# Hybrid RWKV-7 decoder step: part of a slot's gram products moved into the state chain of the slot before

## The chip, the cores and the metric

The kernel runs on one core of a Trainium2 chip. The metric is the device time of one launch in microseconds (us), smaller is better; each kernel is run several times and the median is given. TensorE (PE in the rows) multiplies matrices into PSUM, VectorE (DVE), ScalarE (ACT) and GpSimd (POOL) work on tiles, SyncE (SP) starts transfers. Each engine runs its own instructions in the order in which they are written and waits on semaphores that the others raise.

## What is computed

One layer of a decoder, with 512 prompt rows and 8 sample rows of width 1024, in float32. The part that the change touches is the RWKV-7 branch: 16 heads of size 64, each with a 64 x 64 state that every one of the 512 tokens updates.

```python
def rwkv7_recurrence(state0, r, w, k, v, kk, a):
    def step(S, inp):
        r_t, w_t, k_t, v_t, kk_t, a_t = inp
        sa = jnp.einsum('bhvk,bhk->bhv', S, kk_t)
        S = (S * w_t[:, :, None, :]
             - sa[..., None] * (kk_t * a_t)[:, :, None, :]
             + v_t[..., None] * k_t[:, :, None, :])
        y = jnp.einsum('bhvk,bhk->bhv', S, r_t)
        return S, y
    ...
```

Around it stand a combined input projection (`h @ w_in`, whose columns hold r, k, v, three low-rank inputs and the gates), small low-rank products for decay, rate and gate, a group norm of y, a bonus term, the output gate, a pooling branch, an output projection and a convolutional feed-forward block.

## The kernel before

Every large product is made of three products of split operands (`kstep`, L235): a float32 weight is split into a high part `Wh` (ScalarE) and a low part `Wl` (VectorE). One step of a projection takes one of the eight 128-row pieces of the contraction: six matmuls of 260 or 268 columns. Such a step is called a dense step here; `dense(n)` writes n of them in a row.

The recurrence is computed by chunks of 64 tokens (`NJ` = 8 chunks, `C` = 64). Two heads share the 128 partitions, so the 16 heads make eight passes of `slot(c)`, c = 0 to 7 (`KT` = 8); these are called slots. While slot c runs, the projections K, R and V of slot c + 1 are made by 24 dense steps (eight each, in this order, K and V into PSUM tile `PJ0`, R into `PJ1`), written in between the small matmuls of slot c. `nxt` says that there is a next slot, `prv` that there is one before. A slot on TensorE goes as follows.

- The gram products (L809, L812): for each chunk j the products of the two key-like tiles in `BK` with two 64-column tiles in `ARI`, 64 x 64 pieces of the array, 128 columns. Those of chunks 0 to 3 go into PSUM banks `B[0]` and `B[1]`, those of chunks 4 to 7 into `B[2]` and `B[3]`. VectorE copies each half out with a mask in two instructions (L1264, semaphore `gram_ev`) into `BP` and `KP`.
- The first pair of low-rank products for slot c + 1 (`lora`, L738 and L739), into `PJ1`; transposes of `BK` (`t_in`, L821 and L823) into `B[0]` and `B[1]`; the second lora pair; then the transposes of the masked gram (L830), which wait for the mask `mo0` that VectorE makes (L1267).
- Levels 1 to 5 of a triangular inverse (L855, L865, L889), with 3, 3, 2, 3 and 3 dense steps inside them and one more behind level 3 and level 5. TensorE alternates there with VectorE (`TT`, `XI`) and ScalarE (`TI`). Behind levels 1 and 2 the group norm of the slot before is prepared: `center` and `variance` (L786, L787) write `PJ1`, and VectorE takes the variance out with L1213 (`group_floor`, semaphore `lnv`). The R projection waits for `lnv` before its first step.
- The products that make the state chain ready (L905 to L940), with two dense steps in between.
- The chain, j = 1 to 7: two matmuls on the state (L947), whose result VectorE turns into the next state (L1324, semaphore `s`), and two for the output (L951). Behind each j stands one dense step, but at j = 3 the gate product of the next slot (`gate`, L703, into `PJ1`). VectorE does other work behind its chain steps: at j = 4 to 6 the three read-out steps of the slot before (`group`, L1248, L1251 and L1255, the last with the gate tile `G`).
- A transpose of the last state (L961) into `B[3]`, after ScalarE has copied the output `YF` (L1123) out of `B[2]` and `B[3]`; ScalarE then copies it to `WK`.

The gate tile `G` has two buffers. ScalarE fills one (L1050) after the gate product and after the read-out of the slot before the last has used it (`yg`, and `smp` for the samples).

The text calls VectorE's chain instruction S, numbered by the state that it makes (S6 is made at j = 5).

## Time and profile before

| | |
|---|---|
| median of 3 runs | 1125.6 us (1125.36 to 1127.3) |
| span of the profiled execution, first to last instruction | 1123.1 us |
| TensorE busy | 1078.1 us, 96% |
| VectorE busy | 711.7 us, 63% |
| ScalarE busy | 493.9 us, 44% |
| mean granted clock of TensorE | 0.992 of full |
| slots 0 to 7 | 75 to 464 us of the span |

The span is the profiled execution's own time on the engines; the time of a run also holds what lies around it. In a row of the timeline the first number is the start in us from the span's start, the second how long the row lasted (several instructions of one kind on one engine are merged into one row, with their count at the end), and the brackets at the end tell how long the engine had been idle and who ended that. Ends of matmuls are modelled, and a next matmul often starts before the modelled end; distances between starts are therefore the better measure.

### The profile page before, as it was taken

To read this page: it belongs to the slowest core of one execution; us is meant where nothing else is said; L and a number is where in the kernel's file an instruction comes from. 1 tells how busy PE (TensorE), PEld (TensorE's weight loads), DVE (VectorE), ACT (ScalarE), POOL (GpSimd) and SP (SyncE) were. 2 spreads that over 40 slices of the span, in tenths; PEclk is the share of its full clock that TensorE was granted. 3 is DMA by queue.
4 is the path that set the end of the run, shared out by engine and by line. 5 is a ranking of instruction groups with operands and counts; after the bars stand their busy time and mean duration, and the time that the engine had idled before them with its cause. 6 is when DMAs were issued, how large, how long until landed. Compare 5 with 4: busy or idle time off the path is not lost.

```text
span 1123.1 us, 35037 instructions
## 1 busy us (share of the span) xinstructions
PE 1078.1 (96%) x15522; PEld 1014.0 (90%) x15522; DVE 711.7 (63%) x1164; ACT 493.9 (44%) x814; POOL 86.5 (8%) x144
## 2 busy tenths in 40 slices
PE   4889999999999999999999999999999999999996
PEld 3878888888888888899999999999999999999996
DVE  5566677686776765469915566777776677722236
ACT  1465354463644534353333343665544545422221
POOL 0002203031130302000000000000000000000000
PEclk9899999999999999999999999999999999999998
DMA  9720202112020302189886642142323333262221
GB/s 324 228 78 5 65 4 65 41 27 65 4 65 7 97 4 60 40 245 237 251 233 184 225 132 92 55 130 84 110 79 95 93 95 95 84 185 85 85 61 76
DMA packets 188271, 117.69 MB, mean 105 GB/s; under 512 B 6709, under 2 KB 180427, under 8 KB 187986
## 3 DMA queue, kind: packets, MB, share of 16 engines
q1 hardware_dynamic: 158341, 100.63, 30.3%
q10 hardware_dynamic: 29788, 14.90, 4.9%
q8 instruction: 122, 2.00, 0.7%
q14 instruction: 20, 0.16, 0.0%
HBM read 108.39 MB, written 7.31 MB: 103 GB/s over the span
## 4 chain that ended last, share of the span: by engine, by line
PE 55%; DVE 2%; ACT 0%; issue 0%; DVEq 0%; ACTq 0%
PE PJ L235 34%; PE BB L235 10%; PE PJ L1718 4%; PE PJ L227 2%; PE BB L1630 1%; PE BB L227 1%; DVE XP L2350 0%; DVE XP L2347 0%; PE BB L1825 0%; PE BB L1614 0%; PE BB L1711 0%; PE BB L1834 0%; PE BB L1637 0%; ACT HR L2004 0%; PE PJ L1730 0%
## 5 line engine op out<-in xcount | busy, mean ns | idle before, releaser
L235 PE MATMUL PJ<-Hh,Wh 128*128 128x260 f32 (+1 forms) x1152 | 249.1, 297 | 3.1 <-DVE Hl L514 2.9
L235 PE MATMUL PJ<-Hl,Wh 128*128 128x260 f32 (+1 forms) x1152 | 233.7, 284 | 0.0
L235 PE MATMUL PJ<-Hh,Wl 128*128 128x260 f32 (+1 forms) x1152 | 232.7, 283 | 0.0
L235 PEld LDWEIGHTS PJ<-Hh,Wh 128*128 128x128 f32 x1152 | 177.1, 189 | 16.5 <-issue 8.3
L2153 DVE TENSOR_TENSOR Wl<-RAW,Wh 128x1024 fp32r<-128x1024 f32 (+2 forms) x101 | 117.0, 1160 | 100.8 <-ACT Wh L1886 97.6
L235 PEld LDWEIGHTS PJ<-Hh,Wl 128*128 128x128 f32 x1152 | 179.4, 189 | 0.0
L235 PEld LDWEIGHTS PJ<-Hl,Wh 128*128 128x128 f32 x1152 | 178.9, 189 | 0.0
L1886 ACT ACTIVATE Wh<-RAW 128x1024 fp32r<-128x1024 f32 (+2 forms) x101 | 101.8, 1008 | 159.0 <-PE PJ L235 130.8
L1401 POOL TENSOR_TENSOR MO<-BP,CST 128x512 f32<-128x512 f32 x40 | 62.1, 1559 | 293.1 <-DVE KP L1264 243.1
L2532 DVE SCALAR_TENSOR_TENSOR ACC<-ACC,CP 128x512 f32<-128x512 f32 x88 | 66.1, 751 | 24.3 <-ACT ACC L2101 22.7
L235 PE MATMUL BB<-Hh,Wh 128*128 128x260 f32 x352 | 71.5, 284 | 0.3 <-PEq L241 0.3
L235 PE MATMUL BB<-Hl,Wh 128*128 128x260 f32 x352 | 71.1, 283 | 0.0
L235 PE MATMUL BB<-Hh,Wl 128*128 128x260 f32 x352 | 70.8, 283 | 0.0
L235 PE MATMUL PJ<-SFh,Wh 128*128 128x256 f32 (+1 forms) x308 | 63.6, 288 | 0.0
L235 PE MATMUL PJ<-SFl,Wh 128*128 128x256 f32 (+1 forms) x308 | 62.4, 284 | 0.0
L235 PE MATMUL PJ<-SFh,Wl 128*128 128x256 f32 (+1 forms) x308 | 61.8, 282 | 0.0
L235 PEld LDWEIGHTS BB<-Hh,Wh 128*128 128x128 f32 x352 | 54.3, 188 | 1.2 <-issue 1.2
L235 PEld LDWEIGHTS BB<-Hl,Wh 128*128 128x128 f32 x352 | 54.5, 189 | 0.0
L235 PEld LDWEIGHTS BB<-Hh,Wl 128*128 128x128 f32 x352 | 54.4, 188 | 0.0
L2620 POOL COPY UO<-ACC 128x10 f32 x44 | 7.1, 194 | 538.3 <-DVE ACC L2542 538.3
L235 PEld LDWEIGHTS PJ<-SFl,Wh 128*128 128x128 f32 x308 | 48.0, 189 | 0.0
L235 PEld LDWEIGHTS PJ<-SFh,Wh 128*128 128x128 f32 x308 | 47.6, 189 | 0.2
(423 smaller groups left out, 2154.3 us busy)
## 6 DMA issues: line engine op xcount, KB each, us to landing
RAW<-in_w_in_dram SPq DMA_DIRECT2D x46, 512.0 KB, 5.0
RAW<-in_ffn_up_dram SPq DMA_DIRECT2D x44, 512.0 KB, 3.9
AD<-in_ada_w_dram ACTq DMA_DIRECT2D x21, 512.0 KB, 6.4
RAW<-in_ffn_down_dram SPq DMA_DIRECT2D x16, 512.0 KB, 4.0
AW<-in_ada_w_dram SPq DMA_DIRECT2D x2, 2048.0 KB, 14.1
RAW<-in_w_branch_rwkv_dram SPq DMA_DIRECT2D x8, 512.0 KB, 4.1
RAW<-in_w_out_dram SPq DMA_DIRECT2D x8, 512.0 KB, 4.1
RAW<-in_ada_w_dram ACTq DMA_DIRECT2D x7, 512.0 KB, 4.9
```

What stands on the lines that cost most here:

```text
L227: mm = pe.matmul(out, w[:, slot, kw, :], x[:, kx, c0:c0 + n], start=first and w is Wh and x is xh, stop=last and w is Wl)
L235: mm = pe.matmul(out[:, b, 0:nb[b]], w[:, slot, kw, :], x[:, kx, c0:c0 + nb[b]], start=first and w is Wh and x is xh, stop=last and w is Wl)
L1401: pool.tensor_tensor(MO[:, lv % 2], BP[:, :, 0, :], rows8(CST[:, C_OFF + C * lv:C_OFF + C * (lv + 1)]), ALU.mult).then_inc(S("mo"), 1)
L1630: mm = pe.matmul(B[2 + q % 2][32 * g:32 * g + 32, 0:P], CT[:, kg, :], AD[(2 * q + g // 2) % 4][:, kg, :], start=k == 0, stop=k == KT // 2 ...
L1718: mm = pe.matmul(out, w[:, k, :], x[:, k, c0:c0 + n], start=k == 0 and w is wh and x is MGh, stop=k == KT - 1 and w is wl)
L1886: act.activation(Wh[:, slot, 0:kn], RAW[:, slot, 0:kn], ACT.Copy).then_inc(S("w_hi"), 1)
L2153: dve.tensor_tensor(Wl[:, slot, 0:kn], RAW[:, slot, 0:kn], Wh[:, slot, 0:kn].bitcast(F32), ALU.subtract).then_inc(S("w_lo"), 1)
L2532: dve.scalar_tensor_tensor(cv[:, 0:T], u[:, k:k + T], w, cv[:, 0:T], ALU.mult, ALU.add)
L2620: u = pool.tensor_copy(UO[:, bass.ds(2 * m + r + FT * hf, 1), :].rearrange("p a b -> p (a b)"), U[r][hf][:, T:2 + TN])
```

## The change

- The gram products become a function `gram(c, js)`. Those of chunks 0 to 3 go into `PJ1` and not into `B[0]` and `B[1]`. For slots 1 to 7 they are written into the chain of the slot before, behind j = 5 (chunks 0 and 1) and j = 6 (chunks 2 and 3), where a dense step stood each; slot 0 has them at its own start. They wait for `ar` (the operands are there) and `gte` (ScalarE has copied the gate product out of `PJ1`).
- The two dense steps that stood there go to levels 1 and 2, which have four each while there is a next slot. The order of the 24 steps stays, so R now begins inside level 3 and V inside level 5.
- The first lora pair, which writes `PJ1`, waits for the two evictions of the gram's first half; `t_in` no longer names them, but waits for `wk`.
- The transpose of the last state goes to `B[1]` and not `B[3]`, and does not wait for `YF` any more. The gram's second half does.
- `G` has three buffers, and ScalarE's copy of the gate waits for the read-out of one slot earlier.
- VectorE's masks of the first half read `PJ1`.

```diff
-            G = sb("G", [P, 2, TN], ctx=sc)
+            G = sb("G", [P, 3, TN], ctx=sc)
...
+                def gram(c, js):
+                    if js[0] == 0:
+                        pe.wait_ge(S("ar"), c + 1)
+                        pe.wait_ge(S("gte"), c + 1)
+                    for j in js:
+                        out = (PJ[1][:, j % 2, :], PJ[1][:, 1 - j % 2, :]) if j < 4 else (B[2 + j % 2], B[3 - j % 2])
+                        at = P * (j // 2 % 2)
+                        for h in range(2):
+                            pe.matmul(out[0][bp(h, j), at:at + P], BK[HH[h], j, 0, :],
+                                      ARI[HH[h], j, 0:2, :].rearrange("p s t -> p (s t)"), start=True, stop=True)
...
+                    if js[-1] % 4 == 3:
+                        mm.then_inc(S("gram"), 1)
...
-                    pe.wait_ge(S("ar"), c + 1)
                     if c == 0:
                         pe.wait_ge(S("sho"), 1)
+                        gram(0, (0, 1, 2, 3))
                     after(pe, "s", NJ * c)
-                    for jj in range(2):
-                        if jj == 1:
-                            after(pe, "qm", 2 * c)
-                            after(pe, "wk", c)
...
+                    after(pe, "yf", c)
+                    gram(c, (4, 5, 6, 7))
                     if nxt:
+                        pe.wait_ge(S("gram_ev"), 4 * c + 2)
                         lora(c + 1, 0)
-                    pe.wait_ge(S("gram_ev"), 4 * c + 2)
+                    after(pe, "wk", c)
...
-                        dense(2 if lv == 3 else 3)
+                        dense((4 if nxt else 3) if lv < 3 else 2 if lv == 3 else 3)
...
-                        if j != 3:
+                        if j == 3 and nxt:
+                            gate(c + 1)
+                        elif j in (5, 6) and nxt:
+                            gram(c + 1, (0, 1) if j == 5 else (2, 3))
+                        elif j != 3:
                             dense(1)
-                        elif nxt:
-                            gate(c + 1)
                     pe.wait_ge(S("s"), NJ * c + NJ)
-                    pe.wait_ge(S("yf"), c + 1)
                     for h in range(2):
-                        mm = pe.matmul(B[3][HH[h], 0:C], state(NJ)[HH[h], :], I2[HH[h], :], start=True, stop=True)
+                        mm = pe.matmul(B[1][HH[h], 0:C], state(NJ)[HH[h], :], I2[HH[h], :], start=True, stop=True)
...
                     act.wait_ge(S("mm_g"), c + 1)
-                    after(act, "yg", c - 1)
-                    after(act, "smp", c - 1)
+                    after(act, "yg", c - 2)
+                    after(act, "smp", c - 2)
...
-                        dve.tensor_tensor(out, BB[:, 2 * (b // 2):2 * (b // 2) + 2, at:at + 256].rearrange("p r (q t) -> p r q t", t=P), mask,
+                        src = PJ[1][:, :, at:at + 256] if b < 2 else BB[:, 2:4, at:at + 256]
+                        dve.tensor_tensor(out, src.rearrange("p r (q t) -> p r q t", t=P), mask,
```

The rows below show TensorE's instructions in order at three places, with the semaphores that an instruction waits for; line numbers after the change are a few higher (L947 becomes L953, L951 L957, L809 L797, L812 L800, L821 L827, L855 L861).

Chain step j = 5 of slot 0 on TensorE before: the state matmuls, the output matmuls, then one dense step.

```order
L947 MATMUL BB<-SS,QM 64x64 [waits s]
L947 MATMUL BB<-SS,QM 64x64
L951 MATMUL BB<-QM,SS 64x64 x2
L235 MATMUL PJ0<-Hh,Wh 128x260
L235 MATMUL PJ0<-Hh,Wh 128x268
L235 MATMUL PJ0<-Hl,Wh 128x260
L235 MATMUL PJ0<-Hl,Wh 128x268
L235 MATMUL PJ0<-Hh,Wl 128x260
L235 MATMUL PJ0<-Hh,Wl 128x268
```

The same step after the change.

```order
L953 MATMUL BB<-SS,QM 64x64 [waits s]
L953 MATMUL BB<-SS,QM 64x64
L957 MATMUL BB<-QM,SS 64x64 x2
L797 MATMUL PJ1<-ARI,BK 64x128 [waits gte,ar]
L797 MATMUL PJ1<-ARI,BK 64x128
L800 MATMUL PJ1<-ARI,BK 64x128 x2
L797 MATMUL PJ1<-ARI,BK 64x128 x2
```

The dense step is gone; half of the moved gram, eight matmuls, stands in its place and waits for `gte` and `ar`.

The start of slot 1 on TensorE before: the end of the gram, the lora pair, the first transpose of `BK`.

```order
L809 MATMUL BB<-ARI,BK 64x128 x2
L812 MATMUL BB<-ARI,BK 64x128 x2
L738 MATMUL PJ1<-TWA,WL 128x260 [waits gte,ld_up]
L739 MATMUL PJ1<-TWA,WL 128x260
L821 MATMUL BB<-CST,BK 64x64 [waits gram_ev]
```

The same place after the change.

```order
L797 MATMUL BB<-ARI,BK 64x128 x2
L800 MATMUL BB<-ARI,BK 64x128 x2
L738 MATMUL PJ1<-TWA,WL 128x260 [waits gte,ld_up,gram_ev]
L739 MATMUL PJ1<-TWA,WL 128x260
L827 MATMUL BB<-CST,BK 64x64 [waits wk]
```

The wait for the evictions of the gram's first half has moved from the transposes to the lora pair; the transposes wait for ScalarE's copy `WK`.

The change from level 2 to level 3 in slot 1 on TensorE before: the variance products, level 3's first products, the first dense matmul.

```order
L786 MATMUL PJ1<-QH_655,BONES_49 128x512 [waits y_chain]
L787 MATMUL PJ1<-YH_653,BONES_49 128x512
L855 MATMUL BB<-TI,MO 64x64 [waits ti,mo]
L855 MATMUL BB<-TI,MO 64x64 x15
L235 MATMUL PJ0<-Hh,Wh 128x260
```

The same place after the change.

```order
L786 MATMUL PJ1<-QH_655,BONES_49 128x512 [waits y_chain]
L787 MATMUL PJ1<-YH_653,BONES_49 128x512
L861 MATMUL BB<-TI,MO 64x64 [waits ti,mo]
L861 MATMUL BB<-TI,MO 64x64 x15
L235 MATMUL PJ1<-Hh,Wh 128x260 [waits lnv,alpha,w_lo]
```

The dense block of level 3 now begins with R (`PJ1`) and waits for `lnv`, `alpha` and R's weights; before it continued K (`PJ0`), and R stood behind level 3.

## Rows read from the trace of the kernel before

**Rows 1.** Busy time by stage, slot 2 whole: window, length, each engine's busy time, granted clock, DMA.
```profile
175.69:223.72 48.03, 47.67 (x1157) 41.18 (x1157) 35.21 (x53) 24.23 (x41) 10.19 (x12) 1.00 0.13 35
```

**Rows 2.** Timeline, TensorE, end of slot 2: start, length, engine, line, tile, shapes, count.
```profile
219.77 0.33 PE L947 MATMUL BB<-SS,QM 64*64 64x64 f32 x4
...
221.08 0.33 PE L947 MATMUL BB<-SS,QM 64*64 64x64 f32 x4
...
221.24 0.28 PE L951 MATMUL BB<-QM,SS 64*64 64x64 f32 x4
...
221.46 0.51 PE L235 MATMUL PJ<-Hh,Wh 128*128 128x260 f32 x2
...
222.38 0.33 PE L947 MATMUL BB<-SS,QM 64*64 64x64 f32 x4
...
223.72 0.33 PE L961 MATMUL BB<-CST,SS 64*64 64x64 f32 x4
```

**Rows 3.** Timeline, levels 2 and 3 of slot 2, TensorE and the group floor on VectorE.
```profile
188.81 0.51 PE L235 MATMUL PJ<-Hh,Wh 128*128 128x260 f32 x2
...
191.19 0.69 PE L865 MATMUL BB<-RAW,TT 64*64 64x64 f32 x32
...
193.52 0.69 DVE L1213 TENSOR_SCALAR LNB<-PJ 128x512 f32<-128x512 f32 x1
...
194.04 0.51 PE L235 MATMUL PJ<-Hh,Wh 128*128 128x260 f32 x2
...
195.69 0.40 PE L865 MATMUL BB<-RAW,TT 64*64 64x64 f32 x12
```

**Rows 4.** Timeline, change from slot 2 to slot 3, three engines.
```profile
222.99 0.59 ACT L1123 ACTIVATE YF<-BB 128x512 f32<-128x512 f32 x1
...
223.86 0.28 PE L809 MATMUL BB<-ARI,BK 64*64 64x128 f32 x1
...
225.03 0.69 DVE L1264 TENSOR_TENSOR BP<-BB,CST 128x512 f32<-128x512 f32 x1 [1.99 <-PE BB L812]
...
225.75 0.48 PE L738 MATMUL PJ<-TWA,WL 64*128 64x260 f32 x1
...
226.24 0.68 DVE L1264 TENSOR_TENSOR BP<-BB,CST 128x512 f32<-128x512 f32 x1
...
226.39 0.27 PE L821 MATMUL BB<-CST,BK 64*64 64x64 f32 x2
...
227.49 0.48 PE L738 MATMUL PJ<-TWA,WL 64*128 64x260 f32 x1
...
227.55 0.69 DVE L1267 TENSOR_TENSOR MO<-BP,CST 128x512 f32<-128x512 f32 x1
...
228.30 0.39 PE L830 MATMUL BB<-CST,MO 64*64 64x64 f32 x6
```

**Rows 5.** Timeline, TensorE, two chain steps of slot 7 with nothing between them.
```profile
458.50 0.33 PE L947 MATMUL BB<-SS,QM 64*64 64x64 f32 x4
...
459.23 0.33 PE L947 MATMUL BB<-SS,QM 64*64 64x64 f32 x4 [0.27 <-DVE SS L1324]
```

**Rows 6.** Timeline, VectorE in chain step j = 5 of slot 2.
```profile
220.15 0.29 DVE L1324 SCALAR_TENSOR_TENSOR SS<-BB,PE_,AW 128x64 f32<-128x64 f32 x1 [0.42 <-PE BB L947]
220.35 0.74 DVE L1251 SCALAR_TENSOR_TENSOR YF<-YF,PV,BV 128x512 f32<-128x512 f32 x1
```

**Rows 7.** Slot 0: two waits on the timeline, and two stretches by stage, PEclk behind POOL.
```profile
80.92 0.36 PE L821 MATMUL BB<-CST,BK 64*64 64x64 f32 x2 [2.89 <-DVE KP L1264]
...
92.75 0.46 PE L855 MATMUL BB<-TI,MO 64*64 64x64 f32 x16 [1.32 <-ACT TI L1084]
...
80.90:82.83 1.93, 1.91 (x64) 1.80 (x64) 1.85 (x3) 0.00 (x0) 0.69 (x1) 0.52 0.97 275
82.83:84.40 1.57, 1.57 (x16) 0.90 (x14) 0.00 (x0) 1.37 (x3) 1.08 (x1) 0.50 0.07 17
```

**Rows 8.** Timeline, TensorE, start of slot 7.
```profile
421.77 0.44 PE L830 MATMUL BB<-CST,MO 64*64 64x64 f32 x7 [0.76 <-DVE MO L1267]
```

More of the change, by code:

```diff
@@ L787, in variance @@
                     pe.matmul(out, BONES[:], YH[:], start=False, stop=True).then_inc(S("mm_gn"), 1)
+                def gram(c, js):
[8 more added lines that the diff above has]
+                                      ARI[HH[h], j, 0:2, :].rearrange("p s t -> p (s t)"), start=True, stop=True)
+                        for h in range(2):
+                            mm = pe.matmul(out[1][kq(h, j), 256 + at:256 + at + P], BK[HH[h], j, 1, :],
+                                           ARI[HH[h], j, 0:2, :].rearrange("p s t -> p (s t)"), start=True, stop=True)
+                    if js[-1] % 4 == 3:
+                        mm.then_inc(S("gram"), 1)
                 def slot(c):
@@ L796, in dense @@
                         done[0] += n
-                    pe.wait_ge(S("ar"), c + 1)
                     if c == 0:
                         pe.wait_ge(S("sho"), 1)
+                        gram(0, (0, 1, 2, 3))
                     after(pe, "s", NJ * c)
-                    for jj in range(2):
-                        if jj == 1:
-                            after(pe, "qm", 2 * c)
-                            after(pe, "wk", c)
-                        for j in range(4 * jj, 4 * jj + 4):
-                            at = P * (j // 2 % 2)
-                            for h in range(2):
-                                pe.matmul(B[2 * jj + j % 2][bp(h, j), at:at + P], BK[HH[h], j, 0, :],
-                                          ARI[HH[h], j, 0:2, :].rearrange("p s t -> p (s t)"), start=True, stop=True)
-                            for h in range(2):
-                                mm = pe.matmul(B[2 * jj + 1 - j % 2][kq(h, j), 256 + at:256 + at + P], BK[HH[h], j, 1, :],
-                                               ARI[HH[h], j, 0:2, :].rearrange("p s t -> p (s t)"), start=True, stop=True)
-                        mm.then_inc(S("gram"), 1)
+                    after(pe, "yf", c)
+                    gram(c, (4, 5, 6, 7))
                     if nxt:
+                        pe.wait_ge(S("gram_ev"), 4 * c + 2)
                         lora(c + 1, 0)
-                    pe.wait_ge(S("gram_ev"), 4 * c + 2)
+                    after(pe, "wk", c)
                     for j in range(NJ):
@@ L1047, in gates @@
                     act.wait_ge(S("mm_g"), c + 1)
-                    after(act, "yg", c - 1)
-                    after(act, "smp", c - 1)
-                    act.activation(two(G[:, c % 2, :]), PJ[1][:, :, 0:260], ACT.Copy).then_inc(S("gte"), 1)
+                    after(act, "yg", c - 2)
+                    after(act, "smp", c - 2)
+                    act.activation(two(G[:, c % 3, :]), PJ[1][:, :, 0:260], ACT.Copy).then_inc(S("gte"), 1)
                 def center(c):
@@ L1125, in slot @@
                     after(act, "wk_out", 16 * c)
-                    act.activation(WK[:], B[3][:, 0:C], ACT.Copy).then_inc(S("wk"), 1)
+                    act.activation(WK[:], B[1][:, 0:C], ACT.Copy).then_inc(S("wk"), 1)
                     if nxt:
@@ L1254, in group @@
                         dve.wait_ge(S("gte"), c + 1)
-                        dve.scalar_tensor_tensor(YG[:, c, 0:T], YF[:], par(R_GB + c), G[:, c % 2, 0:T], ALU.add, ALU.mult).then_inc(S("yg"), 1)
+                        dve.scalar_tensor_tensor(YG[:, c, 0:T], YF[:], par(R_GB + c), G[:, c % 3, 0:T], ALU.add, ALU.mult).then_inc(S("yg"), 1)
                 def slot(c):
@@ L1391, in samples @@
                     pool.tensor_scalar(SMP[:, c, 5, :], KB[:, T:TN], 0.5, None, ALU.mult)
-                    pool.tensor_copy(GS[:, c, :], G[:, c % 2, T:TN]).then_inc(S("smp"), 1)
+                    pool.tensor_copy(GS[:, c, :], G[:, c % 3, T:TN]).then_inc(S("smp"), 1)
                 def slot(c):
```

## The prediction

> **What bounds the kernel now.** I read the share of busy time by stage first, then the timeline of TensorE through one slot of the state loop, then that of VectorE beside it. The reader is to see three things. First, the stage that the change edits is bound by TensorE: slot 2 lasts 48.03 us and TensorE is busy for 47.67 of them [rows 1], so an edit pays only if it takes work or stops away from TensorE itself. Second, not all of that busy time is work. A dense step that stands alone between two steps of the chain takes 0.92 us until the next chain matmul (221.46 to 222.38) [rows 2]; three in one block take 2.38 us and two take 1.65 us [rows 3], so one more in a block costs 0.73. The lone step pays 0.19 us for the change from 128-row to 64-row matmuls, and the chain's last matmul pays about the same on the way in (221.24 to 221.46, four short records) [rows 2]. Third, at a slot's start TensorE waits a little for VectorE: the second lora pair takes 0.81 us until L830, the first took 0.64 until L821, and L830 starts 0.06 us after the off-diagonal mask (L1267) ends [rows 4]. That is a wait of 0.17 us.
>
> I write T5 and T7 for the starts of L947 at j = 5 and 7 (219.77 and 222.38 [rows 2]). In the traced slots 1 to 6 this pattern repeats; slots 0 and 7 are costed apart.
>
> **The change part by part, slots 1 to 6.**
>
> (a) Slot start. Half of the gram moves away. All of it takes 1.89 us with the exit to lora (223.86 to 225.75) [rows 4]; if 0.20 of that is the exit (as for the lone dense step), half the matmuls are 0.85, so TensorE gains 0.85. The wait of 0.17 us for the mask goes too: the second half's first eviction now starts where the first half's did, since 16 matmuls stand ahead of it either way, so two evictions, 1.21 us (225.03 to 226.24) [rows 4], leave the path to the mask, and TensorE arrives only 0.85 earlier. L961 no longer waits for YF, 0.03 (222.38 to 223.72 is 1.34 us, 221.08 to 222.38 is 1.30 [rows 2]). Sum -1.05. Late next is the lora eviction on ScalarE: the wait for the first two evictions that now stands ahead of lora is past by then, since S8 ends at about T7 + 0.8 and two evictions take 1.3, while lora is reached at T7 + 1.3 + 0.14 + 0.85 + 0.2, about T7 + 2.5. Queued behind that wait are lora, t_in and everything after it on TensorE. The state's transpose goes to bank B1 now, and t_in waits until ScalarE has copied it; that copy is short and done before lora ends.
>
> (b) Two dense steps move into the blocks of levels 1 and 2: 2 x 0.73 = +1.46. They need no new switch there. Nothing hides them, since TensorE has no idle time in those levels [rows 1].
>
> (c) The R projection now starts at the head of level 3 and not behind it, because K's eighth step ends in level 2. Its first step waits for the group floor (L1213), which frees PJ1: it ends at 194.21 (193.52 + 0.69) while the dense block starts at 194.04 [rows 3]. With the 0.06 us that L830 took after its release, R starts at 194.27: +0.23, on the path. V starts two steps earlier as well; its own release, the norm floor, comes a level before and costs nothing.
>
> (d) The chain. Steps j = 5 and 6 cost 1.305 us each now, 2.61 from T5 to T7 [rows 2]. Without a filler a step took 0.73 us from L947 to L947, the bare way through VectorE and back [rows 5]. With a quarter of the gram, TensorE needs 0.17 for L947, 0.1 for L951 without the switch, and 1.70 / 4 = 0.43 plus a short exit of 0.07 for the gram: 0.77. So step 5 is TensorE's. Step 6 is VectorE's: its S starts 0.38 us after L947 (219.77 to 220.15), the read-out (L1251) 0.20 later, for 0.74 [rows 6]; instructions follow each other there some 0.08 before the earlier one's end (225.03 to 226.24 is two of 0.69 in 1.21 [rows 4]). So S7 can start at T5 + 0.38 + 0.20 + 0.66 = T5 + 1.24, ends 0.28 later, and TensorE follows 0.07 after that: T7 = T5 + 1.59. The two steps go from 2.61 to 1.59: -1.02. Bounds: 1.46 (two bare round trips) to 2.03 (both steps held to the end of a 0.74 read-out). I take the middle one, worked out from the rows of these very steps.
>
> (e) The third gate buffer lets ScalarE copy the gate at j = 3 and not after the output product of j = 6. That costs nothing, and without it the gram at j = 5 could not go ahead. YF waits for that same product and starts at 222.99, T7 + 0.61 [rows 4]. With the chain shortened the product (0.74 like L1251) starts 0.20 after S7 and ends at T7 + 0.59; YF follows at T7 + 0.65 and ends at T7 + 1.24. The gram's second half, which now waits for YF, is due at T7 + 1.44. Nothing is paid while that margin of 0.2 lasts.
>
> A slot: -1.05 + 1.46 + 0.23 - 1.02 = -0.38; six of them -2.3.
>
> **Slot 0.** t_in waits 2.89 us here for VectorE [rows 7]. The first lora pair stood ahead of this wait and now stands behind it, since it shares PJ1 with the gram: +0.64 at the full clock, +1.28 at half. The granted clock is 0.52 and 0.50 in the two stretches after the wait [rows 7]; part of what is pushed back by it leaves the slow stretch, so I take +0.75. Level 1's extra dense step is free: level 2 waits 1.32 us for TI there [rows 7], which swallows 0.73. Level 2's costs 0.73. The chain has no read-outs in this slot: two steps of 0.77, -1.07. The first gram half waits for the gate's copy here; the 2.89 us hide that, since VectorE's own queue sets their end. Sum +0.4.
>
> **Slot 7.** No lora covers the evictions, so L830 waits for the mask, 0.76 us [rows 8], and the mask comes 1.21 earlier: -1.2. The rest of slot 7 is unchanged.
>
> Together: 0.4 - 2.3 - 1.2 = -3.1 us on the execution whose span is 1123.1, so a span of 1120.0. What lies around the span is taken from the median, 1125.6 - 1123.1 = 2.5; then 1122.5, 0.28% less. A measurement of this kernel can tell about 0.2%, 2.25 us, from no change; the three runs lie 1.9 us apart.
>
> **A rule beside the rows.** In slot 0 the clock fell to its lower level, 1.2 GHz, after TensorE had waited 2.89 us [rows 7]. The Trainium skill (TensorE: Matmul & The Clock Gate, "Why this matters for your kernels") says that gaps between bursts of matmuls cost the full clock and are to be avoided; the trace agrees, and by this rule the change looks bad, since it adds a wait for the gate's copy ahead of the first gram. The sum above holds the fall as long as it was.
>
> **The rivals.**
>
> 1. The clock in slot 0 falls for a second stretch as long as the first: rows 7 show 3.5 us at half, so half of it, 1.75, comes on top: 1124.2, within 0.2%. For it: one more wait ahead of the gram. Against: the long wait itself does not grow, as VectorE's queue sets its end. That rule of the clock gate is this rival's mechanism. Chance 0.1. The opposite, no fall, would give some 1.2 less, 1121.3, and lies within the forecast.
>
> 2. The fillers are too short or not cheaper than the dense steps they replace, and both steps take 1.02 or more: VectorE's read-out holds each step to its end, or the gram pieces pay 0.2 at both ends. Then (d) is -0.57, a slot comes to +0.07, slot 0 to +0.9, and the gain is gone: about 1125.7, within 0.2%. For it: VectorE has 0.28 + 0.74 of its own in each of these steps [rows 6]. Against: S6 finds VectorE free, since the read-out ahead of it falls in the 1.3 us step j = 4. Chance 0.2.
>
> 3. Slower: the gram's second half waits for YF. YF waits for the last read-out on VectorE and for the last chain product; the gram, lora and t_in stand in order behind it. From T7 + 1.38 on, each 0.1 us that YF ends late comes back in seven slots. To reach 1127.9 the loss must be 5.4 us against the forecast, 0.77 a slot, so YF would have to end 0.9 us later than I have it. For it: the read-outs now follow each other without the 0.37 us of slack that a dense step gave. Against: YF ended at T7 + 1.20 [rows 4], and VectorE falls behind by 0.1 at most. Chance 0.05, with 1128.5 as its time.
>
> 4. The change does not do what it says: gate copies or `ar` hold the gram at j = 5. Both are raised by VectorE and ScalarE about a step ahead of the gram. The price would be one eviction of 0.59 us (as YF's [rows 4]) in seven slots: 1126.6, within 0.2%. Chance 0.03.
>
> **How the numbers follow.** The forecast has 0.62, with its own range 1120.8 to 1124.0 from the bounds of (d) and of slot 0 and 0.7 us of scatter; about a tenth of it lies above 1123.35. Faster by over 0.2%: 0.56 of it and 0.04 from rival 2's better end, 0.60. Slower: 0.05 of rival 3 and 0.01 from rival 2's worse end, 0.06. Within 0.2%: 0.06 of the forecast, 0.1 of rival 1, 0.15 of rival 2 and 0.03 of rival 4, 0.34. The range reaches from the lower end of the forecast, with a clock that does not fall, to rival 2: 1120.4 to 1125.5.
>
> **What would show it.** In the changed profile, slots 1 to 6 should be 0.4 us shorter each, slot 7 about 1.2, slot 0 longer by 0.4. L947's successor should stand about 0.8 us apart at j = 5 and 6, with no 128-row matmul between; the level 3 dense block should start 0.2 us late with L1213's successor as its releaser; L830's wait for the mask should be gone in slots 1 to 6. The prediction is wrong where these two steps stay over 1.0 us, where the gram's second half starts late behind YF, or where slot 0 grows by more than 1.5 us.

## The result, and the profile after

The changed kernel takes 1118.25 us (median of 5 runs, 1117.8 to 1119.41) against 1125.36 us (5 runs, 1124.1 to 1127.3): ratio 0.9933, 95% interval 0.9922 to 0.9944. That is faster by 7.1 us, more than twice the 3.1 of the forecast and below its range. A second timing of the same program, the second run below, gave a ratio of 0.9958 (0.9942 to 0.9974). The span of the profiled execution fell by as much, from 1123.1 to 1116.0.

The stage that the change edits, by windows, slots 2 to 4 of the changed kernel. Columns as in [rows 1]: the stretch, its length, busy time of TensorE, weight load, VectorE, ScalarE and GpSimd, granted clock, DMA.

```profile
173.33:221.48 48.15, 47.19 (x1158) 40.92 (x1157) 35.66 (x55) 24.01 (x41) 10.18 (x12) 1.00 0.15 40
221.48:269.04 47.56, 47.13 (x1157) 40.85 (x1156) 35.59 (x54) 24.13 (x41) 10.17 (x12) 1.00 0.15 40
269.04:316.63 47.59, 47.16 (x1157) 40.87 (x1157) 35.58 (x54) 24.12 (x41) 10.16 (x12) 1.00 0.15 40
```

Slots 3 and 4 took 47.56 and 47.59 where slot 2 of before took 48.03 [rows 1], with the same number of matmuls: 0.45 less, near the forecast's 0.38. Slot 2 has a stop of 0.6 in it, which is met again below.

The chain, by the timeline of TensorE at the end of slot 3 and the start of slot 4 (start, length, engine, line, tile, shapes, count; the lines have moved: L953 was L947, L957 L951, L968 L961, L827 L821).

```profile
266.16 0.33 PE L953 MATMUL BB<-SS,QM 64*64 64x64 f32 x4
266.32 0.22 PE L957 MATMUL BB<-QM,SS 64*64 64x64 f32 x2
266.34 0.33 PE L800 MATMUL PJ<-ARI,BK 64*64 64x128 f32 x2
...
266.88 0.33 PE L953 MATMUL BB<-SS,QM 64*64 64x64 f32 x4
...
267.73 0.33 PE L953 MATMUL BB<-SS,QM 64*64 64x64 f32 x4
...
269.04 0.33 PE L968 MATMUL BB<-CST,SS 64*64 64x64 f32 x4
269.19 0.33 PE L800 MATMUL BB<-ARI,BK 64*64 64x128 f32 x2
...
270.21 0.48 PE L738 MATMUL PJ<-TWA,WL 64*128 64x260 f32 x1
...
270.85 0.27 PE L827 MATMUL BB<-CST,BK 64*64 64x64 f32 x2
```

The steps j = 5 and 6 take 0.72 and 0.85, together 1.57; in [rows 2] they took 2.61. The gram's first matmul starts beside the 64-row output product (266.34 and 266.32). From the last transpose to t_in it is 1.81 now (269.04 to 270.85) and was 2.67 (223.72 to 226.39 [rows 2, 4]).

The copy that the second half of the gram waits for, ScalarE's timeline there:

```profile
268.43 0.60 ACT L1130 ACTIVATE YF<-BB 128x512 f32<-128x512 f32 x1 [2.86 <-DVE ACC L1262]
```

It ends at 269.03, and L800 starts at 269.19, 0.15 behind the first transpose (L968). Where YF was done 0.2 us earlier, the gram started 0.03 behind that transpose, as in e6 below (L969 there):

```profile
272.92 0.27 PE L969 MATMUL BB<-CST,SS 64*64 64x64 f32 x2
272.95 0.33 PE L800 MATMUL BB<-ARI,BK 64*64 64x128 f32 x2
```

So the margin of 0.2 that the forecast gave is used up, and YF does release the gram in slots 1 to 6. It costs almost nothing yet: the stretch from the last transpose to t_in is 1.80 to 1.81 there, and 1.78 in slot 0, where YF was early. Rival 3's wait is there, at 0.03 us a slot; its price is not.

Level 3, where R begins (timeline, TensorE, slot 3):

```profile
239.56 0.69 PE L861 MATMUL BB<-TI,MO 64*64 64x64 f32 x32
240.50 0.48 PE L235 MATMUL PJ<-Hh,Wh 128*128 128x260 f32 x2 [0.25 <-DVE LNB L1220]
```

That is the wait of term (c), 0.25 plus a later start, 0.28 in all. So the rows that the prediction named look as it said, but for that margin. What does not is slot 0. The longest of TensorE's waits from 60 us to the end of the slots (engine, line, what it waited for, us in total, times, longest), first of before, then of after:

```profile
PE BB L821 <- DVE KP L1264: 3.4, 2, 2.9
PE BB L855 <- ACT TI L1084: 1.7, 2, 1.3
PE BB L855 <- issue: 1.6, 2, 1.1
PE BB L830 <- DVE MO L1267: 0.8, 1, 0.8
PE BB L840 <- issue: 0.5, 2, 0.4
```

```profile
PE PJ L738 <- DVE KP L1272: 2.7, 1, 2.7
PE PJ L235 <- DVE LNB L1220: 1.5, 6, 0.3
PE BB L836 <- DVE MO L1275: 1.2, 1, 1.2
PE BB L861 <- issue: 1.0, 2, 0.6
PE PJ L797 <- ACT G L1057: 0.8, 1, 0.8
PE BB L846 <- issue: 0.6, 1, 0.6
PE BB L861 <- ACT TI L1091: 0.3, 1, 0.3
```

The wait for `TI` in slot 0, 1.3 of before [rows 7], is not in the second list; the 0.3 in both is slot 7's. The clock after slot 0's long wait, by windows of the changed kernel (answering to the two windows of [rows 7]; the clock is the number behind the fifth engine):

```profile
80.54:82.50 1.96, 1.96 (x70) 1.55 (x72) 1.83 (x3) 0.93 (x3) 0.73 (x1) 1.00 0.94 268
82.50:84.40 1.90, 1.90 (x70) 1.56 (x70) 0.29 (x1) 1.74 (x4) 1.11 (x2) 1.00 0.07 15
```

It is 1.00 here and was 0.52 and 0.50. Cut into stretches at the same instructions, the two traces differ as follows (us; slot 0 from its gate product L703 to its last transpose, of which levels 3 to 5 and the products up to L927, the same to 0.02, are left out; its last stretch begins at L927).

| stretch | before | after | forecast | measured |
|---|---|---|---|---|
| head, to L703 of slot 0 | 74.45 | 74.07 | 0 | -0.4 |
| slot 0, L703 to t_in and on to L830 / L836 | 9.56 | 8.84 | +0.75 | -0.7 |
| slot 0, to level 1 | 2.79 | 2.64 | 0 | -0.15 |
| slot 0, level 1 | 5.96 | 5.25 | 0 | -0.7 |
| slot 0, level 2 | 4.54 | 5.25 | +0.73 | +0.7 |
| slot 0, last stretch with the chain | 12.09 | 10.91 | -1.07 | -1.2 |
| slots 1 to 6 | 289.6 | 286.65 | -2.3 | -3.0 |
| slot 7 | 47.2 | 46.1 | -1.2 | -1.1 |
| the rest | 658.7 | 658.1 | 0 | -0.6 |

### The profile page after: what moved, and what is told of

It is laid out like the page before. It is cut to its first block, busy times and chain, and to the rows that moved or that the text cites. A ratio compares the mean times of both kernels' runs of the same rounds, so it can differ in the third digit from the quotient of the medians.

```text
span 1116.0 us, 35028 instructions
## 1 busy us (share of the span) xinstructions
PE 1071.1 (96%) x15522; PEld 1009.3 (90%) x15522; DVE 713.6 (64%) x1164; ACT 492.7 (44%) x814; POOL 86.5 (8%) x144
## 4 chain that ended last, share of the span: by engine, by line
PE 55%; DVE 2%; ACT 0%; issue 0%; DVEq 0%; ACTq 0%
PE PJ L235 34%; PE BB L235 10%; PE PJ L1726 4%; PE PJ L227 2%; PE BB L1638 1%; PE BB L227 1%; DVE XP L2358 0%; DVE XP L2355 0%; PE BB L1833 0%; PE BB L1622 0%; PE BB L1719 0%; PE BB L1842 0%; PE BB L1645 0%; ACT HR L2012 0%; PE PJ L1738 0%
## 5 line engine op out<-in xcount | busy, mean ns | idle before, releaser
L1409 POOL TENSOR_TENSOR MO<-BP,CST 128x512 f32<-128x512 f32 x40 | 58.3, 1464 | 285.2 <-DVE KP L1272 228.7
L1306 DVE COPY TT<-BB 128x512 f32<-128x512 f32 x40 | 27.6, 690 | 50.3 <-PE BB L895 50.2
```

The lines of the kernel that those rows point to most:

```text
L1306: dve.tensor_copy(by_type(TT), pairs(0, 2)).then_inc(S("tt"), 1)
L1409: pool.tensor_tensor(MO[:, lv % 2], BP[:, :, 0, :], rows8(CST[:, C_OFF + C * lv:C_OFF + C * (lv + 1)]), ALU.mult).then_inc(S("mo"), 1)
```

## The experiments

Each group of four kernels was timed beside fresh runs of the kernel before: medians of 1124.67 us for the first four, 1124.87 for the next four, then 1124.61 and 1124.49. Ratios are to these.

**How far the two programs repeat.** Copies of before and after.

> The kernel before, unchanged, with a second trace. Theory A (what the forecast missed lies in slot 0 of the execution it was summed against: a clock that fell there and two engines that met): slot 0 again 52 us or, in an execution whose clock does not fall there, 50.5 to 51.5; slots 4 and 5 again 48.0. Theory B (the 1.25 us stop in slot 6 and its like belong to the program and come in every execution at the same place): slot 6 again 49.2 us; if the stops move, they are scatter of an execution.

> The changed kernel, unchanged, with a second trace. Theory A: slots 3 to 6 again 47.57 us each, ratio to before about 0.9935. If slot 0's gain was the luck of one execution, slot 0 is 1 to 2.5 us longer than the 49.2 us of the first trace in this one, and the runs scatter by that much.

Measured: before again 1124.72 (ratio 1.0001, 0.9988 to 1.0013); after again 1119.73 (0.9958, 0.9942 to 0.9974). The same programs spread over 5 us, and the run's mean granted clock sorts them. In the 18 traces a mean of 0.995 or more goes with one stretch of 3.4 us at half clock in the head and none in slot 0 (the last microseconds of every span are at half too), a lower mean with more. Of the 104 runs of before that stand beside the experiments, the 28 at a mean clock of 0.995 or more average 1122.7, the 61 at 0.993 or less 1125.4. Of the 11 runs of after, the 7 at 0.995 or 0.996 average 1118.3 and the 4 at 0.992 or 0.993 average 1120.6. All five of the first timing were at 0.995 or 0.996. At equal clock the gain is 4.4 to 4.8 us.

**Slot 0 by itself.** The first edit is after with slot 0 started as before, the second before with slot 0 started as after.

```diff
 # e3, on after (also: VectorE reads these banks, and slot 0's first lora pair goes ahead of the wait for the evictions)
-                        pe.wait_ge(S("gte"), c + 1)
+                        if c > 0:
+                            pe.wait_ge(S("gte"), c + 1)
-... if j < 4 else (B[2 + j % 2], B[3 - j % 2])
+... if j < 4 and c > 0 else (B[j // 4 * 2 + j % 2], B[j // 4 * 2 + 1 - j % 2])
 # e4, on before
+                        pe.wait_ge(S("gte"), 1)
+                    BG = [PJ[1][:, 0, :], PJ[1][:, 1, :], B[2], B[3]] if c == 0 else B
... # the gram and its masks use BG, and the first lora pair goes behind the evictions
```

> The changed kernel, but slot 0 starts as in the kernel before: its first gram half goes to banks B0 and B1 without waiting for the gate copy, and the first lora pair stands ahead of the wait for the evictions. The forecast's sum for slot 0 says that the old start is 0.75 us shorter: 0.75 faster than the changed kernel. Theory A: the old start brings back the fallen clock or the meeting of GpSimd and VectorE: 1 to 2.5 us slower than the changed kernel, all of it in slot 0.

> The kernel before, but slot 0 starts as in the changed kernel: its first gram half goes to PJ1 behind the gate copy, and the first lora pair stands behind the evictions. The forecast's sum says 0.75 us slower than before. Theory A: 1 to 2 us faster than before, all of it in slot 0.

Measured: 1119.7 (0.9954, 0.9939 to 0.9969) and 1125.11 (1.0006, 0.9997 to 1.0016). Neither differs from its parent, so neither the 0.75 of the forecast's sum nor the 1 to 2.5 of theory A showed in the time, which could miss the smaller one. In both traced executions the clock was down for 6.8 us in slot 0. The way in which slot 0 starts is not where the 4 us lie; the fall of the clock comes with either start.

**The two halves of the change.** In e5 the dense steps move and the gram stays; in e6 the gram moves and the dense steps stay behind its pieces.

```diff
 # e5, on before
-                        dense(2 if lv == 3 else 3)
+                        dense((4 if nxt else 3) if lv < 3 else 2 if lv == 3 else 3)
-                        if j != 3:
-                            dense(1)
-                        elif nxt:
-                            gate(c + 1)
+                        if j == 3 and nxt:
+                            gate(c + 1)
+                        elif j != 3 and not (j in (5, 6) and nxt):
+                            dense(1)
 # e6, on after
-                        dense((4 if nxt else 3) if lv < 3 else 2 if lv == 3 else 3)
+                        dense(2 if lv == 3 else 3)
                             gram(c + 1, (0, 1) if j == 5 else (2, 3))
+                            dense(1)
```

> The kernel before with one part of the change: the two dense steps of chain steps 5 and 6 go to levels 1 and 2, nothing takes their place, and the gram stays whole at the slot's start. Theory A (the prices read in the changed trace add up): chain -1.05, levels 1 and 2 +1.46, R's wait +0.28, so slots 1 to 6 are 0.7 us longer than before (48.7) and the kernel 3 to 4 us slower than before. Theory C (taking the 128-row steps out of the chain is the gain, the gram only rides along): slots 1 to 6 shorter than 48.0, faster than before.

> The changed kernel, but the two dense steps stay in the chain, each behind its gram piece, and levels 1 and 2 have three again. Theory A: the slot's start stays 1.03 shorter, each of the two chain steps is 0.43 longer than before: slots 1 to 6 about 47.8, 0.2 less than before and 0.25 more than the changed kernel; in all 0 to 2 us faster than before, 2 to 3 slower than the changed kernel. If the gram pieces were free beside a dense step, slots 1 to 6 would be 47.0.

Measured: e5 1131.72 (1.0057, 1.0043 to 1.007), 6.9 slower and not 3 to 4; e6 1122.06 (0.9976, 0.9967 to 0.9986), 2.8 faster, a little more than the 0 to 2 expected. A slot without stops is 49.25 in e5 and 47.75 in e6, against 48.0 and 47.57. The levels of e5 pay what was forecast (5.95 and 5.96 for levels 1 and 2, from 5.22 and 5.23, and 0.3 more in level 3 for the norm), but from the start of the chain it takes 11.65 to the last transpose and not 11.03. Its waits tell why (same columns as above):

```profile
PE BB L947 <- DVE SS L1324: 4.6, 14, 0.4
PE BB L821 <- DVE KP L1264: 3.4, 2, 2.9
PE BB L961 <- ACT YF L1123: 3.3, 6, 0.6
```

and ScalarE's timeline at the end of a slot of e5:

```profile
325.36 0.60 ACT L1050 ACTIVATE G<-PJ 128x520 f32<-128x520 f32 x1 [9.70 <-DVE ACC L1255]
325.86 0.59 ACT L1123 ACTIVATE YF<-BB 128x512 f32<-128x512 f32 x1
326.97 0.22 ACT L1126 ACTIVATE WK<-BB 128x64 f32<-128x64 f32 x1 [0.51 <-PE BB L961]
```

With two gate buffers G waits for the read-out, YF queues behind G, and the transpose L961 waits 0.55 for YF in each of six slots. That is nearly all of the 0.62 by which e5's last stretch is longer; so with the chain shortened, the third buffer and the other bank of the transpose keep some 0.55 a slot off the path, though no run changes them alone. To the forecast they cost nothing, and it did not ask what they spare.

The steps j = 5 and 6 of e5 have nothing between them, and its timeline of TensorE shows what the gram costs there:

```profile
323.10 0.33 PE L947 MATMUL BB<-SS,QM 64*64 64x64 f32 x4
...
323.82 0.33 PE L947 MATMUL BB<-SS,QM 64*64 64x64 f32 x4 [0.27 <-DVE SS L1324]
...
324.68 0.33 PE L947 MATMUL BB<-SS,QM 64*64 64x64 f32 x4 [0.41 <-DVE SS L1324]
```

They take 0.72 and 0.86 empty, and 0.72 and 0.85 with a quarter of the gram in each. Both steps last as long as the way through VectorE does, and the moved gram fills a wait: it is free. In e6 a chain step with a dense step and a quarter of the gram takes 1.74 (268.15 to 269.89 at j = 5), 0.43 more than with the dense step alone: with no wait left to fill, the quarter pays its bare price. The gram's move by itself gives 0.25 a slot, the dense steps' move on top of it 0.18.

**One dense step later.** The norm wait at R's first step can be avoided: the second of the moved steps goes to level 4, so K's eighth step ends later and R starts behind the wait.

```diff
-                        dense((4 if nxt else 3) if lv < 3 else 2 if lv == 3 else 3)
+                        dense((4, 3, 2, 4, 3)[lv - 1] if nxt else 2 if lv == 3 else 3)
```

> The changed kernel with one dense step moved from level 2 to level 4, so that R begins behind K's last step in level 3 and its wait for the group floor has 0.73 us to pass. Theory A: that wait of 0.28 us goes in six slots, slots 3 to 6 are 47.3 us, 1.7 us faster than the changed kernel. If something else holds level 3's dense block, no change.

Measured: 1116.72 (0.993, 0.9917 to 0.9943); the time alone does not tell it from the first timing of after (0.9933). A slot without stops is 47.30, 0.27 below after, and the wait for `LNB` is gone from its list. A window over its slot 3:

```profile
222.90:270.20 47.30, 47.12 (x1158) 40.86 (x1157) 35.58 (x54) 24.24 (x42) 10.17 (x12) 1.00 0.14 39
```

So term (c) is real and removable: TensorE is busy for as long as in after (47.13) and 0.26 less idle.

**A shorter wait in slot 0.** e8 is e7 with VectorE's split of a weight block (`lo(5)`) moved behind slot 0's first mask; e9 does this alone to before.

```diff
                 bonus(0)
-                lo(5)
-                dve.wait_ge(S("out"), 64)
                 for c in range(KT):
...
                     for b in range(4):
+                        if c == 0 and b == 3:
+                            dve.wait_ge(S("out"), 64)
...
                     if prv:
                         value(c)
+                    else:
+                        lo(5)
```

> The kernel of e7_r_later, and in slot 0 VectorE makes the low half of the next K weight behind the first mask and not ahead of the gram's evictions. Theory A: VectorE reaches the evictions 1.14 us earlier, TensorE's wait in slot 0 shrinks from 2.67 to about 1.5 us and the clock does not fall there: 1.1 us faster than e7_r_later where its clock did not fall, up to 2.5 where it did; the runs scatter less. If the clock in slot 0 has nothing to do with that wait, it still falls in about a third of the runs.

> The kernel before, with one thing of slot 0 changed: VectorE's split of a later weight block (lo(5)) stands behind the first off-diagonal mask and no longer ahead of the first gram evictions. Theory: TensorE's wait of 2.9 us ahead of slot 0's state matmuls shrinks to about 1.7, and the granted clock no longer falls there; that gives 1.2 us for the wait and 1.3 to 2.4 for the clock: about 1122.4 against about 1125.0 for the kernel before, ratio 0.9975 to 0.998, with a trace that shows no stretch at half clock in slot 0. Rival: the split only comes back later in VectorE's queue, or the clock falls all the same: slot 0 stays at 51.5 to 52.2 us and the time within 0.1% of before.

Measured: e8 1116.28 (1116.06 to 1116.96; 0.9923, 0.991 to 0.9935), the fastest version here; e9 1122.83 (0.9989, 0.9978 to 1.0). The wait of e9 in the trace (timeline, TensorE):

```profile
79.60 0.27 PE L821 MATMUL BB<-CST,BK 64*64 64x64 f32 x2 [1.75 <-DVE KP L1266]
```

1.75 instead of 2.89 [rows 7], and the clock stayed up in this slot. The time fell by 1.8, not by 2.6: five of twelve runs had a mean clock of 0.995 or more and averaged 1121.9, the four lowest 1124.15, so at equal clock it is 0.8 to 1.2 below before, about the wait itself (1.14). Two more things moved in its slot 0: level 1's first products now wait 0.96 for VectorE, which has the split ahead of the copies that they need, and level 1 takes 4.98 and not 5.96, for a reason that the next experiment shows. That the clock stayed up is read from one execution; of the other runs, most have a mean clock under 0.995.

**The scan beside GpSimd.** GpSimd's mask of level 2 waits in slot 0 for VectorE's scan (e10); e11 is e9 and e10 together.

```diff
                             pool.wait_ge(S("mm_tt"), LEVELS * c + 1)
+                            if c == 0:
+                                pool.wait_ge(S("lc"), 2)
```

> The kernel before, with one wait added in slot 0: GpSimd's mask of level 2 starts only when VectorE's scan (LC) has ended. Theory: the scan took 1.9 to 2.3 us because GpSimd's mask ran beside it and takes 1.22 now; level 2's wait for TI, 1.32 in the traced execution and 0.9 in a second one, falls below 0.4 and the time by 0.6 to 1.0 us: about 1124.2, ratio 0.9993. Rival: what is beside the scan is not its cause (scan still over 1.8 us), or the mask, now later, holds level 2 itself: within 0.1% of before or above it.

> The kernel before with both edits of slot 0 (the split behind the first mask, GpSimd's mask behind the scan). Theory: the first timing's gain of 7.1 us is 3.3 us of the steady terms (slots 1 to 7 as forecast) and some 3.5 of clock and waits in slot 0 that the edit touched by accident; these two edits take the second part without the edit: about 1121.7, ratio 0.9970, slot 0 some 49.0 to 49.8 us. Rival: the second part belongs to the change itself or lies outside slot 0: this kernel stays above 1123.5.

Measured: e10 1124.11 (0.9997, 0.9987 to 1.0008), e11 1122.6 (0.9986, 0.9975 to 0.9996). The scan, on VectorE's timeline, in before and in e10:

```profile
86.56 2.27 DVE L1179 TENSOR_TENSOR_SCAN LC<-CST,SW 128x512 f32<-128x512 f32 x1
```

```profile
86.81 1.21 DVE L1179 TENSOR_TENSOR_SCAN LC<-CST,SW 128x512 f32<-128x512 f32 x1
```

and in e9, without the added wait:

```profile
84.80 1.23 DVE L1179 TENSOR_TENSOR_SCAN LC<-CST,SW 128x512 f32<-128x512 f32 x1
```

GpSimd's mask began at 86.48 in before, 0.08 ahead of the scan; kept away, it leaves the scan at 1.21, and slot 0's level 1 takes 4.89 and not 5.96 (5.54 in the copy of before, whose scan took 1.86). The Trainium skill (SBUF — State Buffer, "Who interferes with whom") says that a VectorE instruction with two inputs in SBUF contends with a GpSimd instruction that reads SBUF, which these two are; the traces agree, with 1.21 alone and 2.27 together. The mechanism is shown; 0.65 to 1.07 us of one slot are below what the timing of e10 can tell from nothing. e11 missed its 1121.7 by 0.9, and its time is that of e9: in e9 the scan takes 1.23 already and ends, at 86.03, as GpSimd's mask begins (85.98), so the second edit had nothing left to take.

**Where the code lies.** Some of TensorE's stops have no releaser ("issue"), most of them in the middle of a group. The longer ones stand at the same place in both traces of a program: L861 in slots 1 and 7 and L846 in slot 2 of after, L855 in slots 6 and 7 of before. Waits that are met at once were put ahead of TensorE's stream; two of them go into one instruction.

```diff
 # e12, on after: 128 instructions
+                for _ in range(257):
                     pe.wait_ge(S("ld_id"), 16)
 # f1 on before, f3 on after: 64 (f2 and f4: 128, a quarter of them at the line above)
+                for _ in range(129):
                     pe.wait_ge(S("ct"), 1)
```

> The changed kernel with 128 more instructions in TensorE's stream, all waits that are met at once, at its very start, while TensorE waits for its first load. They do nothing but move each later instruction by half of one 16 KB instruction transfer. Theory: TensorE's stops in the middle of a group without a releaser (0.6 to 1.0 us at L861 in slot 1 and L846 in slot 2, the same places in five kernels) sit where the stream crosses into a transfer that came late; they leave these two places and turn up elsewhere or not at all. The time moves by less than 2 us either way: 1116.5 to 1120.5. Rival: the stops belong to these matmuls (their banks, their operands): they stay at L861 of slot 1 and L846 of slot 2.

> The kernel before with 64 more instructions (waits that are met) ahead of TensorE's stream, in a gap of 11 us where it waits for the first weights: a quarter of one 16 KB instruction transfer. Theory: the stops move (L855 of slot 6, 1.0 to 1.25 us in five traces, goes), the slots without a stop stay at 48.0 us, and the time moves by up to 3 us either way: 1121.5 to 1127.5. Rival (only the changed kernel's place is special): the time stays at 1124.6 within 0.1%.

> The same with 128 instructions, half a transfer. Theory: stops at other places again, slots without one at 48.0, time between 1121.5 and 1127.5. Rival: 1124.6 within 0.1%.

> The changed kernel with 64 more instructions in the same gap. Theory: slots without a stop at 47.57, stops elsewhere, time between 1116.5 and 1122; the mean of before minus after over the three places is 4 to 5 us (0.44 in six slots, 1.1 in slot 7, 0.7 in slot 0, and in the mean half of the clock stretch of 1.3). Rival: the first place was a lucky one for the changed kernel alone, and at other places before minus after is 2 us or less.

> The changed kernel with 128 more instructions, placed so that the head of the kernel is not held. Theory: as the kernel with 128 instructions at the very start, slots 1 and 2 without a stop at 47.57 and slots 3 to 6 with stops of 0.6 to 1.6 each, and about 1.2 us less than it since the head is not held: about 1121.5. Rival: the loss of that kernel was the head alone: 1118.5 to 1119.8.

Measured, with the lengths of slots 1 to 7 and the start of slot 0's gram in the traced execution:

| kernel | us | ratio (95%) | gram of slot 0 | slots 1 to 7 |
|---|---|---|---|---|
| before | 1124.6 | 1 | 75.4 | 48.1 48.0 48.2 48.0 48.0 49.3 47.2 |
| f1, before + 64 | 1126.76 | 1.0022 (1.0011 to 1.0032) | 76.6 | 48.9 48.0 48.0 48.0 48.0 48.1 50.4 |
| f2, before + 128 | 1127.79 | 1.0038 (1.0024 to 1.0052) | 79.6 | 47.9 48.0 48.0 48.0 48.2 48.0 46.4 |
| after | 1119.73 | 0.9958 (0.9942 to 0.9974) | 75.9 | 48.2 48.2 47.6 47.6 47.6 47.6 46.1 |
| f3, after + 64 | 1123.73 | 0.9993 (0.9982 to 1.0004) | 77.0 | 47.6 47.6 47.6 47.6 47.6 48.9 49.1 |
| f4, after + 128 | 1125.18 | 1.0005 (0.9995 to 1.0015) | 81.0 | 47.6 47.6 47.6 48.8 49.0 48.0 45.5 |
| e12, after + 128 at the start | 1122.82 | 0.9981 (0.9969 to 0.9992) | 78.2 | 47.6 47.6 48.7 49.2 48.7 48.2 45.7 |

The stops left their places, as the theory had it: slots 1 and 2 of the moved versions of after have none, and others do; f2 has none at all. They belong to where the code lies, not to these matmuls. The times of e12, f2, f3 and f4 all lie above what was put down for them, and two things went otherwise. The waits were not hidden: in e12 each instruction holds TensorE for 0.1 us, and the head of these kernels is 1.1 to 5 us longer (f4's traced head has a longer stretch at half clock too), so their times are compared only with one another at the same number. And one place gave a far longer stop, in slot 7 of f1 (timeline, TensorE; windows; DMA by queue from 438.5 to 442.5):

```profile
438.94 0.63 PE L891 MATMUL BB<-TT,RAW 64*64 64x64 f32 x28
441.42 0.33 PE L891 MATMUL BB<-TT,RAW 64*64 64x64 f32 x4 [1.85 <-issue]
```

```profile
437.00:440.50 3.50, 2.57 (x72) 2.29 (x72) 0.60 (x1) 1.20 (x2) 1.26 (x1) 1.00 0.57 144
440.50:443.00 2.50, 1.58 (x34) 1.36 (x37) 0.69 (x1) 0.00 (x0) 0.00 (x0) 1.00 0.03 7
443.10:446.50 3.40, 3.40 (x30) 3.28 (x21) 0.69 (x1) 0.00 (x0) 0.00 (x0) 0.50 0.00 0
```

```profile
q8 instruction: 1, 0.02, 1.8%
```

TensorE stops after 28 of 32 equal matmuls for 1.85 us, 0.7 us after an instruction transfer has begun (at 438.84, for 1.15), and 1.7 us after the stop the granted clock is 0.50 for 3.4 us. f3 has the same (2.1 us, clock 0.50 from 438.2 to 441.6). It is so with all of them: in the 18 traces each of the 58 stops without a releaser in the slots ends 2.2 to 2.9 us after an instruction transfer of 16 KB has begun. A trace has some 72 such transfers in the slots, and about one moment in eight lies so far behind one. By this the stops are waits for the next instructions; most transfers come in time and stop nothing. The Trainium skill (Advanced Engine Details and Errata, "ISA Cache") has instructions cached in lines of 16 KB, 256 instructions; the transfers in these traces have that size, and that a shift by a quarter or a half of it moves the stops fits. What sets off a transfer, and why a few come too late, no run here shows.

What follows for the change: at one number of added instructions, after against before is 0.9993 / 1.0022 = 0.9971 with 64 and 1.0005 / 1.0038 = 0.9967 with 128, against 0.9958 with none: 3.3, 3.7 and 4.7 us, each uncertain by about 1.7. The mean is 3.9, a little under the 4 to 5 that was expected. With the runs taken directly it is 3.0, 2.6 and 4.9 by the medians, and 2.7 and 3.0 at the two other places by the means, uncertain by 1.1 and 1.4: a gain is there at every place, but the rival's 2 us or less at the other places is not excluded. The 7.1 of the first timing was not found again. The forecast's 3.1 lies within what the other places give; the range, drawn for the first place alone and from one execution, did not hold its time.

## Why the mechanism was right and the size was not

**Terms (a) to (e), slots 1 to 6: right.** The parts of slot 5, before and after: start 4.58 to 3.54, -1.04 (forecast -1.05); levels 1 and 2 from 5.22 and 5.23 to 5.95 and 5.96, of which two dense steps are 1.46 (forecast +1.46); level 3's head +0.28 (+0.23); the last stretch with the chain 12.13 to 11.03, -1.10 (-1.05, with the 0.03 of L961). Together -0.40, forecast -0.38. Both kernels keep their lengths wherever their code lies: 47.9 to 48.2 and 47.6 in slots without a stop. From 48.0 to 47.57 six slots make -2.6, forecast -2.3. In two places the way to the number was not the right one. Term (d) had step 5 bound by TensorE, at 0.77; e5, with nothing in that step, shows the same 0.72, so VectorE's way sets both steps and the gram only fills it. Term (e) was called nothing while a margin of 0.2 lasts; the margin is gone, at 0.03 a slot, and e5 shows what is paid without the third buffer.

**Slot 7: right**, -1.1 for -1.2. The mask releases the transposes 4.57 us after the slot's start in before (417.20 to 421.77 [rows 8]) and 3.40 in after, 1.17 earlier for 1.21. The wait itself did not go: it is 1.22 now and was 0.76, since TensorE reaches the place earlier still, with half of the gram and a wait of 0.55 for the evictions gone ahead of it.

```profile
415.16 1.09 PE L836 MATMUL BB<-CST,MO 64*64 64x64 f32 x30 [1.22 <-DVE MO L1275]
```

**Slot 0: wrong, and the largest miss.** "Sum +0.4" measured -2.1. Two terms failed. First, the sum "holds the fall as long as it was": the traced execution of before paid 3.08 and 2.79 for two stretches that take 1.91 and 2.64 at the full clock (as its slot 5), 1.3 us, and that of after paid nothing (the prediction had put 1.2 on a fall that stays away, and 1.75 on a second one). The mask's wait, 0.17, goes here too, as in the other slots, and had been left out; lora behind the wait cost 0.63 for 0.75. Second, level 1: the wait of 1.32 for `TI` [rows 7] was taken as a room of which 0.73 is used up and 0.6 stays. The whole wait went, since its cause, a scan that ran beside GpSimd for 2.27 us, was not there in after (scan 1.22): -0.7. The forecast read the wait's length and not what made it. Nor is this a lasting gain of the edit: in f3, the same kernel with its code moved, the scan meets GpSimd again (1.77) and level 1 takes 5.46. Level 2 (+0.7) and the chain (-1.2 for -1.07) were right.

**A rule and rival 1.** The clock did not fall a second time, so rival 1 was wrong in these traces. The rule of the Trainium skill that the prediction weighed (TensorE: Matmul & The Clock Gate, "Why this matters for your kernels"), that gaps between bursts cost the full clock, is borne out in its direction by the traces: with one wait of 2.9 us in slot 0 the clock fell in all seven traces (before, e1, e3, e5, e10, f1, f2; 3.4 to 6.8 us at 1.2 GHz), with 0.8 and then 2.7 in six of eight (not in the two of the unshifted after), with 1.5 to 1.8 in none of three (e8, e9, e11). So the edit does not keep the clock up by itself, and the fall that after was spared in the first profile is in part luck. Whether the edit makes it rarer stays open: 7 of 11 runs of after have a mean clock of 0.995 or more, and 28 of 104 of before, but 2 of 6 in after's second timing.

**What lies around the span.** It was taken as 1125.6 - 1123.1 = 2.5 from a median over other executions. Every later run whose time and span are known together shows 1.7 to 1.9. The profiled execution of before was thus about 0.7 below the median it was compared with, and the forecast 0.7 too high for that reason alone.

**What had no term.** The stops: slots 1 to 6 of before are 289.6 - 6 x 48.0 = 1.6 us longer than six slots without a stop, those of after 1.25, of e12 4.5. Code was taken to cost only its instructions. Head and rest, whose code is the same, moved by -0.4 and -0.6 between these two executions; the copies of before and after moved there by as much. So of the -7.1 some 3.5 are the terms that were named, 0.2 the mask in slot 0, 0.7 the scan, 1.3 the clock of one execution, and the remaining 1.4 stops and scatter.

**What stays open.** Why the clock falls in one execution and not in another of the same program with the same wait; how much of the difference between the three places (3.3, 3.7 and 4.7) is scatter; and which places of the code would give the fewest stops, which was not searched for. The gains of e7 over after (0.27 in each of six slots) rest on waits; that of e8 over e7 rests on a wait of 1.1 less in slot 0 and on five runs whose clock stayed up.

## What to carry to other kernels

A filler between two steps of a dependent chain should fit into the wait that the step has anyway: the same two places took 0.72 and 0.86 empty, 0.72 and 0.85 with a quarter of the 64-row gram, and 1.30 each with a 128-row step, while the long blocks took the moved steps at their bare 0.73. How much of the 1.30 is the longer work and how much the change of shape, 0.2 each way by [rows 2], no run separates. Before costing what an edit does to a wait, find what makes that wait, since a cause that is an accident of timing goes away with any edit. Where less than half a per cent is at stake, compare two programs at more than one place of their code, and sort the runs by granted clock, before a gain is put down to the edit.

## What the runs showed of the hardware that was not expected

- TensorE stops without a releaser for 0.15 to 2.1 us, at places that move when 64 or 128 idle instructions are put ahead; all 58 such stops in the slots of the 18 traces end 2.2 to 2.9 us after a 16 KB instruction transfer has begun.
- Such a stop was followed, in both traces with one of about 2 us, by 3.4 us at a granted clock of 0.50, and the slot was some 3 us longer (50.4 and 49.1 against 47.2 and 46.1).
- An instruction that only waits for what is already there took TensorE about 0.1 us each when 128 stood in a row (the head of e12 began its first transposes at 16.66 and not at 4.45).
- VectorE's scan of 128x512 took 1.21 to 1.24 alone and 1.77 to 2.27 when GpSimd's 128x512 product ran beside it.
- Eight 64-row matmuls of 128 columns between two chain steps added nothing to a step of 0.72 that waits for VectorE, and 0.43 to one that a 128-row step had filled.
